# Diff-attention values computed by token half, with packs of the expert search alternating between the halves

**Profile.** How to read it: one execution, slowest core, us unless ns; L and a number is a source line. 1 busy time by engine, 2 the same in 40 slices (tenths; PEclk the granted TensorE clock), 3 DMA queues, 4 the chain that set the end, 5 groups by cost and what they waited for, 6 DMA issues and landing times.

```text
span 379.8 us, 5869 instructions; the slowest of 8 cores (374.5 to 379.8 us)
## 1 busy us (share of the span) xinstructions
PE 253.8 (67%) x2294; PEld 137.6 (36%) x2294; DVE 225.4 (59%) x596; ACT 110.5 (29%) x243; POOL 78.6 (21%) x85
## 2 busy tenths in 40 slices
PE   4799999999989999996883263263266533333333
PEld 4577775666757678553341010010011100000000
DVE  0588897775832121268220989988988655544544
ACT  3651666466872123222003310310311000000000
POOL 1001000000000000027033152253278734500000
PEclk9799999999999999998687555555555555555555
DMA  7999899799999921988999999999999999999993
GB/s 140 293 341 331 257 314 312 236 296 331 350 339 338 345 105 38 281 281 278 303 318 349 338 343 346 337 347 343 336 308 343 328 342 338 336 333 349 337 339 126
DMA packets 19024, 114.36 MB, mean 301 GB/s; under 512 B 2613, under 2 KB 3637, under 8 KB 6453
## 3 DMA queue, kind: packets, MB, share of 16 engines
q0 software_dynamic: 9360, 67.11, 52.1%
q1 hardware_dynamic: 9637, 46.88, 38.5%
HBM read 113.72 MB, written 0.26 MB: 300 GB/s over the span
## 4 chain that ended last, share of the span: by engine, by line
PE 38%; DMA 24%; DVE 23%; ACT 5%; issue 5%; POOL 2%; another core or an unknown queue 1%; SPq 1%; DVEq 0%; POOLq 0%; ACTq 0%
DMA ring<-uv,idx 21%; PE PS L505 12%; DVE dot_junk L1363 8%; PE PS L629 5%; PE PS L437 3%; PE PS L439 3%; PE PS L438 3%; DMA xT<-x_t 3%; POOL ring L1428 2%; PE PS L628 2%; PE PS L496 2%; ACT act L1002 1%; PE PS L658 1%; PE PS L646 1%
## 5 line engine op out<-in xcount | busy, mean ns | idle before, releaser
L770 PE MATMUL PS<-ring,diag 128*32 128x256 f32 x512 | 69.2, 634 | 103.9 <-DVE diag L1350 101.4
L1428 POOL DMA_INDIRECT ring<-uv,idx x63 | 71.3, 1132 | 216.0 <-DVE idx L1287 131.0
L1363 DVE CUSTOM_DVE_ANT_0 dot_junk<-ring,h2dup 128x1024 f32<-128x1024 f32 x64 | 78.2, 1221 | 30.0 <-DMA ring<-uv,idx 30.0
L770 PEld LDWEIGHTS PS<-ring,diag 128*32 128x32 f32 x512 | 12.9, 140 | 159.9 <-DVE diag L1350 148.3
L1002 ACT ACTIVATE act<-dots 128x1 f32<-128x1 f32 x64 | 13.0, 203 | 141.9 <-DVE dots L1363 141.9
L1350 DVE TENSOR_SCALAR diag<-stack,act,gate 128x32 f32<-128x32 f32 x64 | 24.2, 378 | 32.2 <-ACT act L1002 32.0
L437 PE MATMUL PS<-w_hi,h_hi 128*128 128x512 f32 x64 | 26.6, 415 | 6.8 <-DVE chunk_lo L1073 6.6
L439 PE MATMUL PS<-chunk_lo,h_hi 128*128 128x512 f32 x64 | 25.8, 402 | 0.0
L438 PE MATMUL PS<-w_hi,h_lo 128*128 128x512 f32 x64 | 25.6, 401 | 0.0
L505 PE MATMUL PS<-pq_chunk,h2T 128*32 128x256 f32 x256 | 21.9, 453 | 2.1 <-issue 1.9
L629 PE MATMUL PS<-PT,xin 128*128 128x384 f32 (+1 forms) x64 | 20.7, 446 | 0.0
(11 more groups left out here) (238 smaller groups left out, 413.1 us busy)
## 6 DMA issues: line engine op xcount, KB each, us to landing
chunk<-w_in SPq DMA_DIRECT2D x12, 1024.0 KB, 15.8
pq_chunk<-w_pq SPq DMA_DIRECT2D x8, 1024.0 KB, 20.3
w_value<-w_in SPq DMA_DIRECT2D x4, 1024.0 KB, 15.1
late_chunk<-w_in SPq DMA_DIRECT2D x2, 1024.0 KB, 16.5
xin<-x SPq DMA_DIRECT2D x4, 512.0 KB, 18.5
w_branch<-w_bf SPq DMA_DIRECT2D x2, 1024.0 KB, 22.1
w_branch<-w_bd SPq DMA_DIRECT2D x2, 1024.0 KB, 22.6
late_chunk<-w_out SPq DMA_DIRECT2D x2, 1024.0 KB, 27.7
```

What stands on the lines that cost most here:

```text
L770: ins = mm(bank(Y_BANK[t])[q * HOWN:(q + 1) * HOWN, 0:QUARTER], diag[:, j % 4, :], ring[j % RING][:, D + q * QUARTER:D + (q + 1) * QUARTER ...
L1363: nc.vector.tensor_tensor_reduce(out=dot_junk, in0=ring[j % RING][:, 0:D], in1=h2dup[t], scale=1.0, scalar=0.0, op0=ALU.mult, op1=ALU.add, ...
L1428: nc.gpsimd.indirect_dma_start(ring[j % RING], None, uv, bass.IndirectOffsetOnAxis(ap=idx[:, j:j + 1], axis=0)).then_inc(gathered[j % RING ...
```

**Starting point.**

- time, median of 3 (lowest to highest): 381.21 us (381.08 to 382.14)
- the profiled execution: its time: 381.68 us
- span of its slowest core; of all cores: 379.8 us; 374.5 to 379.8 us
- busy: PE, DVE, ACT, POOL: 67%, 59%, 29%, 21%
- DMA: bytes, mean rate: 114.36 MB, 301 GB/s
- of these the gathers (software queue): 67.11 MB, 9360 packets
- chain that ended last: PE, DMA, DVE: 38%, 24%, 23%

**Computes.**

```python
def _token_mixer(h, ...):                                 # h = rmsnorm(x with 16 meta tokens)
    proj = h @ w_in
    ...
    o  = _blocked_attention(dq, dk, dv, chunk_ids, chunk_ids)   # 2 maps x 4 heads, values of 128
    od = o[:, 0] - lam * o[:, 1]
    od = _rmsnorm(od, diff_subln_g) * (1.0 - lam_init)
    y_a = od as (T, 512)
    ...
    y_b = forgetting attention, 8 heads, values of 64, as (T, 512)
    merged = g_a * (y_a @ w_branch_diff) + g_b * (y_b @ w_branch_fox)
    return merged @ w_out

def _peer(h, w_q, subkeys, u, v):                         # h = rmsnorm(x + mixer)
    q = (h @ w_q).reshape(T, 8, 2, 128)
    s = einsum("nhcd,hckd->nhck", q, subkeys)             # 128 keys for each half of a query
    s1, i1 = top_k(s[:, :, 0], 16);  s2, i2 = top_k(s[:, :, 1], 16)
    best, pos = top_k(s1[..., :, None] + s2[..., None, :], 16)
    eidx = the 16 pairs as i1 * 128 + i2                  # 8 heads x 16 experts a token
    gate = softmax(best)
    act  = gelu(einsum("nd,ned->ne", h, u[eidx]))
    return einsum("ne,ned->nd", gate * act, v[eidx])
```

**Change tried.** The diff values are computed in two calls, one for each token half, into banks 2 and 6: four heads side by side in four 32-column tiles in place of two heads in two 64-column tiles. The norm, scale and transpose of the values go by half as well. The second half comes after the first two branch products, where the first product of token half 1 was; that product goes in two parts into the gaps of output product 0, and the last branch product after the key scores of pack 0. Output product 0 is cut in two, with the transpose of the second value half between. Merge 1 moves behind the top search of pack 0 on VectorE, and the packs alternate between the token halves. The tanh of the second gate goes ahead of `keys_mix` on ScalarE. The loads of the last expert query weights are swapped, the second waiting for the second value half. The index of slot 0 is formed ahead of the match-replace operations, and that of slot 1 on GpSimd in three dependent steps in place of six. Left out below: the position of `final` 0, the transposed index arithmetic of `keys`, and registrations.

```diff
@@ -273,10 +273,10 @@
     ("PT", 5), ("keys_mix", 0), ("keys_mix", 1), ("keys_mix", 2), ("keys_mix", 3), ("keys_mix", 4), ("keys_mix", 5), ("keys_mix", 6),
-    ("keys_mix", 7), ("value_diff", 0), ("value_fox", 0), ("ydT", 0), ("value_fox", 1), ("branch", (0, 0)), ("branch", (0, 1)), ("branch", (1, 0)), ("merge", 0),
-    ("out", 0), ("half_branch", 0), ("h2", 0), ("half_branch", 1), ("sums", 0), ("pq", 0), ("merge", 1), ("pqT", 0), ("keys", 0), ("h2dup", 0),
-    ("out", 1), ("h2", 1), ("sums", 1), ("pq", 1), ("pqT", 1), ("keys", 1), ("pq", 2), ("pqT", 2), ("keys", 2), ("pq", 3), ("pqT", 3), ("keys", 3),
-    ("h2dup", 1)],
+    ("keys_mix", 7), ("value_diff", 0), ("value_fox", 0), ("ydT", 0), ("value_fox", 1), ("branch", (0, 0)), ("branch", (0, 1)), ("value_diff", 1), ("merge", 0),
+    ("out_first", 0), ("ydT", 1), ("out", 0), ("half_branch", 0), ("h2", 0), ("half_branch", 1), ("sums", 0), ("pq", 0), ("pqT", 0), ("keys", 0),
+    ("branch", (1, 1)), ("h2dup", 0), ("merge", 1), ("out", 1), ("h2", 1), ("sums", 1), ("pq", 1), ("pqT", 1), ("keys", 1), ("pq", 2), ("pqT", 2),
+    ("keys", 2), ("pq", 3), ("pqT", 3), ("keys", 3), ("h2dup", 1)],
             "ACT": [
...
@@ -286,9 +286,9 @@
     ("score", 5), ("score", 6), ("PT", 1), ("gate_read", 0), ("score", 7), ("PT", 2), ("PT", 3), ("PTm", 0), ("PT", 4), ("PT", 5),
-    ("out", 0), ("keys_mix", 0), ("keys_mix", 1), ("keys_mix", 2), ("keys_mix", 3), ("keys_mix", 4), ("keys_mix", 5), ("keys_mix", 6),
-    ("keys_mix", 7), ("value_diff", 0), ("gate_read", 1), ("ydT", 0), ("yf", 0), ("merge", 0), ("h2", 0), ("pq", 0), ("pqT", 0), ("merge", 1), ("h2dup", 0), ("h2", 1), ("soft", 0), ("pq", 1), ("pqT", 1),
-    ("pq", 2), ("pqT", 2), ("pq", 3), ("pqT", 3), ("h2dup", 1)],
+    ("gate_read", 1), ("out", 0), ("keys_mix", 0), ("keys_mix", 1), ("keys_mix", 2), ("keys_mix", 3), ("keys_mix", 4), ("keys_mix", 5), ("keys_mix", 6),
+    ("keys_mix", 7), ("value_diff", 0), ("ydT", 0), ("yf", 0), ("merge", 0), ("value_diff", 1), ("ydT", 1), ("h2", 0), ("pq", 0), ("pqT", 0), ("h2dup", 0), ("merge", 1),
+    ("h2", 1), ("soft", 0), ("pq", 1), ("pqT", 1), ("pq", 2), ("pqT", 2), ("pq", 3), ("pqT", 3), ("h2dup", 1)],
             "DVE": [
...
@@ -297,8 +297,8 @@
     ("PTm", 0), ("gate_read", 1), ("keys_mix", 0), ("keys_mix", 1), ("keys_mix", 2), ("keys_mix", 3), ("keys_mix", 4), ("keys_mix", 5),
-    ("keys_mix", 6), ("keys_mix", 7), ("value_diff", 0), ("merge", 0), ("out", 0), ("h2", 0), ("h2row", 0), ("merge", 1), ("top", 0), ("choose", (0, 0)), ("out", 1), ("h2", 1),
-    ("choose", (0, 1)), ("soft", 0), ("h2row", 1)]}
+    ("keys_mix", 6), ("keys_mix", 7), ("value_diff", 0), ("merge", 0), ("value_diff", 1), ("out", 0), ("h2", 0), ("h2row", 0), ("top", 0), ("merge", 1), ("choose", (0, 0)),
+    ("out", 1), ("h2", 1), ("choose", (0, 1)), ("h2row", 1), ("soft", 0)]}
         def choice(m):
...
@@ -324,6 +324,7 @@
         PQ_BANK, PQT_BANK = (1, 0), (6, 4)
+        VALUE_BANK, YDT_BANK = (2, 6), (5, 4)
         MIXED = [1, 3, 4, 5, 6, 7]
...
@@ -413,8 +414,9 @@
             sp.dma_start(subk, subkeys_t).then_inc(subk_in, 16)
+            load(pq_chunk[3], landed["PQ1"], w_pq, 3)
+            sp.wait_ge(s["yd_psum"], 2)
             load(pq_chunk[2], landed["PQ1"], w_pq, 2)
-            load(pq_chunk[3], landed["PQ1"], w_pq, 3)
             for c in range(2):
...
@@ -630,21 +632,19 @@
-            def value_diff(_):
+            def value_diff(t):
                 pe.wait_ge(s["mix_late"], KD - 1)
-                for j in range(2):
-                    for f in range(KD):
-                        if j == 0 and f % 4 == 0:
-                            pe.wait_ge(landed["DV"][f // 4], 16)
-                        if j == 0 and f == KD - 1:
-                            pe.wait_ge(s["mix_early"], KD)
-                            pe.wait_ge(s["mix_late"], KD)
-                        for h in range(2):
-                            head = 2 * j + h
-                            ins = mm(PS[h * OWN:(h + 1) * OWN, 2 * W + j * P:2 * W + (j + 1) * P], mix_diff[:, f, head, :, :].rearrange("p b q -> p (b q)"),
-                                     w_value[0][:, f, head * DV:(head + 1) * DV], start=(f == 0), stop=(f == KD - 1))
+                for f in range(KD):
+                    if f % 4 == 0:
+                        pe.wait_ge(landed["DV"][f // 4], 16)
+                    if f == KD - 1:
+                        pe.wait_ge(s["mix_early"], KD)
+                        pe.wait_ge(s["mix_late"], KD)
+                    for head in range(4):
+                        ins = mm(PS[head * HOWN:(head + 1) * HOWN, VALUE_BANK[t] * W:VALUE_BANK[t] * W + DV], mix_diff[:, f, head, 2 * t:2 * t + 2, :].rearrange("p b q -> p (b q)"),
+                                 w_value[0][:, f, head * DV:(head + 1) * DV], start=(f == 0), stop=(f == KD - 1))
                 ins.then_inc(s["yd_psum"], 1)
...
@@ -660,18 +660,19 @@
-            def ydT(_):
-                pe.wait_ge(s["yd_ready"], 1)
-                pe.wait_ge(s["PTm_low"], 2)
-                pe.wait_ge(s["PTm_high"], 4)
-                for j in range(2):
-                    ins = nc.tensor.transpose(PS[:, 6 * W + j * P:6 * W + (j + 1) * P], yd[:, j, :], ident[:, :])
-                ins.then_inc(s["ydT_psum"], 1)
+            def ydT(t):
+                pe.wait_ge(s["yd_ready"], t + 1)
+                if t:
+                    pe.wait_ge(s["mT_ready"], 1)
+                nc.tensor.transpose(bank(YDT_BANK[t])[:, 0:P], yd[:, t, :], ident[:, :]).then_inc(s["ydT_psum"], 1)
             def branch_part(t, n, ks):
+                pe.wait_ge(s[("yT_ready", "yf_ready")[n]], 1 if n else t + 1)
                 if t == 0:
-                    pe.wait_ge(s[("yT_ready", "yf_ready")[n]], 1)
                     pe.wait_ge(branch_in[n], 16 + 16 * 2)
+                if (t, n) == (1, 1):
+                    pe.wait_ge(s["PTm_low"], 2)
+                    pe.wait_ge(s["PTm_high"], 4)
                 return four(bank(BRANCH_BANK[t][n])[:, 0:QUARTER], lambda k: yT[:, n, k, TOKENS[t]], lambda q, k: w_branch[n][:, k, q * QUARTER:(q + 1) * QUARTER],
...
@@ -679,7 +680,7 @@
             def half_branch(part):
-                ins = branch_part(1, 1, range(2 * part, 2 * part + 2))
+                ins = branch_part(1, 0, range(2 * part, 2 * part + 2))
                 if part:
...
@@ -695,9 +696,16 @@
+            def out_part(t, ks):
+                return four(bank(OUT_BANK[t])[:, 0:QUARTER], lambda k: mT[:, t, k % 2, k // 2, :], quarter(out_chunk), ks, wait_pair("O"), ks[0] == 0, ks[-1] == KD - 1)
+
+            def out_first(_):
+                pe.wait_ge(s["mT_ready"], 1)
+                out_part(0, range(KD // 2))
+
             def out_(t):
                 pe.wait_ge(s["mT_ready"], t + 1)
-                four(bank(OUT_BANK[t])[:, 0:QUARTER], lambda k: mT[:, t, k % 2, k // 2, :], quarter(out_chunk), range(KD), wait_pair("O")).then_inc(s["out_done"], 1)
+                out_part(t, range(KD) if t else range(KD // 2, KD)).then_inc(s["out_done"], 1)
...
@@ -715,7 +723,7 @@
-                t, p = divmod(m, 2)
+                p, t = divmod(m, 2)
                 pe.wait_ge(s["h2T_ready"], t + 1)
...
@@ -723,7 +731,7 @@
                     pe.wait_ge(s["pqs_ready"], m - 1)
-                four(bank(PQ_BANK[p])[:, 0:2 * P], lambda k: h2T[:, t, k % 2, k // 2, :], quarter(pq_chunk[2 * p:2 * p + 2]), range(KD),
+                four(bank(PQ_BANK[t])[:, 0:2 * P], lambda k: h2T[:, t, k % 2, k // 2, :], quarter(pq_chunk[2 * p:2 * p + 2]), range(KD),
                      wait_pair(f"PQ{p}")).then_inc(s["pq_done"], 1)
...
@@ -765,10 +773,11 @@
                     pe.wait_ge(s["last_v"], 16)
-                t = j // (2 * TOPK)
+                m, e = divmod(j, TOPK)
+                t = m % 2
                 for q in range(4):
                     ins = mm(bank(Y_BANK[t])[q * HOWN:(q + 1) * HOWN, 0:QUARTER], diag[:, j % 4, :],
-                             ring[j % RING][:, D + q * QUARTER:D + (q + 1) * QUARTER], start=(j % (2 * TOPK) == 0), stop=(j % (2 * TOPK) == 2 * TOPK - 1))
+                             ring[j % RING][:, D + q * QUARTER:D + (q + 1) * QUARTER], start=(m < 2 and e == 0), stop=(m >= 2 and e == TOPK - 1))
                 ins.then_inc(s["y_done"], 1)
...
@@ -940,15 +949,14 @@
-            def value_diff(_):
-                act.wait_ge(s["yd_psum"], 1)
-                for j in range(2):
-                    after(nc.scalar.activation(y_junk, PS[:, 2 * W + j * P:2 * W + (j + 1) * P], ACT.Square, accum_out=ssy[:, j:j + 1]))
-                root(ssy[:, 2:4], ssy[:, 0:2], DV, "y_std")
-
-            def ydT(_):
-                act.wait_ge(s["ydT_psum"], 1)
-                copy(yT[:, 0, :, :].rearrange("p j q -> p (j q)"), PS[:, 6 * W:6 * W + 4 * OWN], "yT_ready", subg[:, 0:1])
+            def value_diff(t):
+                act.wait_ge(s["yd_psum"], t + 1)
```

(59 more changed lines are left out.)

**Forecast.** A TensorE chain bounds the kernel up to the first expert gather, DMA engines after. Gather 2's data starting at 174.2 instead of 176.4 us gave 381.2 - 2.2 = 379.0; predicted 379.1 us, range 376.9 to 382.0.

**Effect.** The kernel needs nearly the same time, 0.47% less.

The changed kernel takes 379.74 us (median of 10, 378.19 to 381.94) against 381.38 us for the kernel before (median of 10, 380.90 to 382.90). The ratio is 0.9953, 95% interval 0.9932 to 0.9973, so about 1.8 us less.

The account below looks back on a forecast made before the run.

Parts of the forecast that it names:

- What bounds the kernel: Near 149 us: TensorE chain until the first expert gather, then DMA engines, 64 gathers of some 3.1 us each.
- Value halves: Diff values: 3.64 us become two halves of about 1.8; merge transpose moves from 153.95 to about 151.9 us.
- Scores of the first pack: Scores of pack 0, after an output product with one more transpose (0.25 us): about 1.9 us earlier.
- Index 0 and index 1: First two gather indices: 0.3 us from no match-replace wait, about 0.9 from three steps; gathers at 166.3 and 169.2 us.
- Gather 2: Third expert gather: gains little, from 173.82 to about 173.1 us, as merge 1 now precedes the choice.
- The sum: DMA engines at the first gathers: data of gather 2 start at 174.2 instead of 176.4 us, gain 2.2 us.
- The hole: DMA idle around the first gathers: about 2.9 us before; 0.8 left between data of gathers 1 and 2.
- The other side: Output product 1 waits for the top search: token half 1 and first dot 2 to 4 us later, about 383.5 us.
- the ring: Late in the gather stream: feared to run dry near 217 us if gather 16 (214.14) came 2 to 4 us later.

**Why the prediction was right, with several terms mis-sized.**

The prediction was that only the DMA traffic behind the first gathers counts, and that the change lets it begin 2.2 us sooner. The main cause of the measured 1.8 us is of that kind: gather 1 (the gathers are the indirect loads of expert rows, numbered from 0) is issued 2.05 us sooner, 29.65 us after the start of the value products instead of 31.70, and from gather 1's data on the DMA engines carry an uninterrupted stream to the end. In the kernel before, their last pause lay right ahead of these data, between 32.75 and 34.5 us after the start of the value products on seven of eight cores (a share of 0.2 or less over a quarter of a microsecond); in the changed kernel no core's share falls so low there. Two parts of the change bring gather 1 forward. The value and merge chain brings the scores sooner, and the indices are formed faster. Each was run alone: with the old indices put back the mean span was 1.16 and 1.18 us below the kernel before on two chips, with the new indices alone 0.82 (+- 0.34) below on one chip and 0.28 (+- 0.64) on another, and with the whole change 2.08.

- **What bounds the kernel.** The prediction said that after the first gather only DMA traffic counts. Holding back the first two gathers by 6.7 us each, which moved the third by 4.6, cost 5.8 us of the end; by this, traffic that is late here stays late. In the changed kernel the engines ran at a share of 0.98 and more from 176 us on, and at 334 to 345 GB/s from 200 us on. The Trainium skill, DMA: Bandwidth & Descriptors, Specifications, gives about 358 GB/s of HBM for one core; the trace agrees, with its 334 to 345.
- **Value halves.** It said that four 32-column tiles save no work and that the gain is in the place of the second half. The halves took 1.88 and 1.75 us against 3.64; the merge transpose came 1.76 us sooner after the start of the value products. The prediction moved the transpose by 2.05 us, from 153.95 to 151.9; its own term, one branch product of three in 5.32 us, is 1.77 and gives 152.2, and that is what was measured.
- **Scores of the first pack.** Expected 1.9 us sooner, measured 1.36 (the top search starts 24.45 us after the value products, before 25.81). The transpose put into the output product cost 0.26 us, and output product 0 with half a branch product took 4.92 us with it instead of 4.52.
- **Index 0 and index 1.** Expected 0.3 and 0.9 us. Index 0 gained 0.26. Index 1 gained only about 0.4: three dependent steps took 2.17 us where six took 2.62, because the instructions in them take 0.25 to 0.39 us each where most of the old ones took 0.19 to 0.20. So gather 1, forecast 3.1 us sooner (172.31 to 169.2), gained 2.05: this is the largest miss of the prediction, and it adds up from all the terms above.
- **Gather 2.** The prediction let it gain 0.7 us, from 173.82 to 173.1, as the remainder of 1.9 us less the 1.2 of merge 1. It gained 0.16 (33.21 to 33.05 us after the value products), since the 1.9 was 1.36 and merge 1 (the merge of the second token half), now standing ahead of the choice of the next indices, took 1.2 of it.
- **The sum.** It takes the later of two moments: gather 1's data are through 1.06 + 3.1 us after its issue starts, and gather 2's can start 0.94 after its own. Before: max(31.70 + 4.16, 33.21 + 0.94) = 35.86. After: max(29.65 + 4.16, 33.05 + 0.94) = 33.99. The difference is 1.87 us; the prediction had 2.2, and 1.8 were measured. That 2.2 came out so near is in part luck: gather 1 was forecast a whole microsecond too early, and this did not reach the result only because the forecast took gather 2, the later of the two, as the limit. The same sum gives 1.40 for the chain with the old indices (measured 1.16 and 1.18) and 0.70 for the new indices alone (measured 0.82 and 0.28). With the first two gathers held back it gives 6.5 us more than for the changed kernel (measured 5.9), and with merge 1 behind the choice a gain of 2.03 us on the kernel before, where 1.27 (+- 0.23) was measured: there it is clearly too high, and why is open. The 3.1 us is an estimate from 67.11 MB in 64 gathers at 340 GB/s. The moments of the sum are too early, by nearly the same amount in both kernels: counted from the start of its issue gather 1 landed 6.4 to 7.8 us later on the four cores before that have a record of it, that is 38.3 to 39.5 us after the value products, and 6.5 to 7.3 us later on six cores of the changed kernel, 36.2 to 36.9. Gather 2 landed at 42.6 to 42.9 us on three cores before and at 40.1 and 41.0 on two after.
- **The hole.** The prediction spoke of a hole of 2.9 us of which 0.8 would be left, between gather 1's data and gather 2's. The sum with measured issues leaves 0.18 there, and on the page's core of the changed kernel the DMA share is 0.85 or more in every half microsecond from 173.5 to 176.5 us. But that core still shows about 2.6 us of idle DMA engines from 165 to 176 us, because the weights were through sooner too and a new gap opened ahead of gather 0. The sooner loads are worth nothing by themselves: with them held back to their old start the kernel took 378.84 us, ratio 0.9947, no slower than with them (0.9953). The Trainium skill, Trainium Kernel Development and Optimization, Key Constraints, has transfers issued by different engines share the same 16 DMA engines and interleave; this run agrees, for the held loads only filled up the idle time around the gathers (share 0.93 and 0.82 instead of 0.68 and 0.67).
- **The other side.** The feared delay came: output product 1 ended at 177.4 us, about 6 us later than before, and gather 4 waited for it until 177.7. It cost nothing. Gathers 2 and 3 kept the DMA engines busy (share 1.01 from 176 to 180 us), and the first dot product with a gathered row had room. On the pages' cores it came at 207.3 us after 208.8 before. Over all eight cores it came at 192.7 to 196.0 us on four and at 204.5 to 208.8 on the other four before, and at 199.0 to 207.6 after. That its time does not set the end is seen in the kernel before alone: from the start of the value products to the end the four early cores took 238.35 us on average and the four late ones 238.39. Gather 16 went out at 212.7 instead of 214.1 on the pages' cores, and the ring never ran dry: the DMA share was 0.99 from 200 to 224 us, though the sixteen buffers were all asked for by 203 us. Putting merge 1 even later, behind the choice, moved gather 4 by about 2.6 us more, and the kernel still stayed 1.27 us below the kernel before.
- **Alternate packs.** The prediction gave nothing to the new order of the expert packs, and with the old order put back the kernel took 379.38 us, ratio 0.9955.

What is not settled is how the 2 us divide to better than about 0.3 us, and whether merge 1 behind the choice is a little better or up to some 0.8 us worse.

**What to carry to other kernels.**

Where a long uninterrupted stream of transfers ends the kernel, find the moment from which it is uninterrupted, and ask what came last there: the landing of the transfers ahead, or the issue of the next. Here only that moment moved the end, as far as the runs resolve it. Starting other loads sooner, or filling a hole ahead of it, changed the busy share and not the time. And when the first term of such a maximum is shortened, look up the second first: here gather 2, whose issue moved by 0.16 us only, takes over by the sum after 1.87 of the 2.05 us.

Cores that start a stage at different times can still be compared to hundredths of a microsecond by offsets from a common instruction; absolute times of two profiles on different cores (140.24 and 140.61 us for the same start here) hide effects of that size.

**What the runs showed of the hardware that was not expected.**

In the changed kernel TensorE idles 3.06 us until merge 1 is there, and then output product 1 (that of the second token half) takes 5.39 us for 64 instructions, where the same product took about 3.6 us before. The granted clock falls from 1.00 to a mean of 0.61 between 172 and 176 us, that is, part of the stretch runs at 1.2 in place of 2.4 GHz: single matmuls go from 0.39 us to 0.65 and back.

```profile
171.14 0.44 PE L690 MATMUL PS<-ident,merged 128*128 128x128 f32 x2 [3.06 <-DVE merged L1253]
...
172.50 0.39 PE L507 MATMUL PS<-late_chunk,mT 128*32 128x256 f32 x2
...
173.01 0.65 PE L507 MATMUL PS<-chunk,mT 128*32 128x256 f32 x2
...
176.35 0.39 PE L507 MATMUL PS<-late_chunk,mT 128*32 128x256 f32 x2
```

The wait alone does not decide it. All eight cores of this execution idled there for 3.06 to 3.09 us; on six of them the clock fell, and on cores 0 and 4 it stayed at 1.00, with the whole product in 3.66 us.

On GpSimd, arithmetic on one value a partition took 0.19 to 0.20 us for a two-tensor instruction, 0.26 to 0.29 us for a tensor-scalar one with one operation and 0.25 to 0.39 us for one with two, so ten instructions in six steps took 2.62 us from the first to the next gather's issue and six in three steps 2.17.
